# A two-layer encoder trunk: the norm's scale applied behind the matmuls, routing in fewer steps, loads reordered, and two matmul steps moved into the first projection

## The edit

- For the routing and for the gated embedding `h` itself is transposed; `rstd`, one number per token, is multiplied in behind the matmul, in the logits on VectorE, in the tokens' high and low parts, and as the scale of the sigmoid.
- The low part of the tokens is made on VectorE after the choice of experts, no longer on GpSimd.
- The counts take two matmuls in place of eight pairs, over a wider operand `Mall`. The dispatch of k = 0 to 3 is done for token tile 0 as soon as its 0/1 matrix is there. The table `ctl` is made before the last two k. The first expert's gate and up matmuls read `mTs` directly, waiting for one k at a time.
- The identity alone is loaded ahead of z0; the rest of the constants, the feature rows, and the router's weights come behind it.
- Of z1, the steps k = 0 and 1 of tile 0 are multiplied between tile 1's transposes and the wait for their copies.

```diff
 O_BANK = (0, 1)
-DISP_BANK = (6, 7, 0, 1, 2, 3, 4, 6)
+DISP_BANK = (4, 6, 7, 0, 1, 2, 3, 6)
 GU_BANK, H_BANK, Y_BANK = 4, 5, 6
...
                     load(layer, kind)
+                    if layer == 0 and kind == "z0":
+                        sp.dma_start(cst[:, C_TRI:NCONST], const[:, C_TRI:NCONST]).then_inc(loaded["const"], 16)
...
-                pool.wait_ge(*s_th.at(l))
-                nc.gpsimd.tensor_tensor(tok_hl[1], hn[:, :, :], tok_hl[0].bitcast(F32), ALU.subtract).then_inc(s_tl.sem, 1)
                 tile_roots(l, 2)
...
-            act.dma_start(per_part[:, :], by_part).then_inc(loaded["gain"], 16)
-            small = ROWS_ROPE + ROWS_DIFF + ROWS_BIAS
-            act.dma_start(per_feat[:, :], by_feat[0:small].partition_broadcast(P)).then_inc(loaded["small"], 16)
-            act.dma_start(vmf[:, 0:ROWS_LAM], by_feat[small:small + ROWS_LAM].partition_broadcast(P)).then_inc(
-                loaded["small"], 16)
+            gains_ = COLS_GAIN + COLS_NORM
+            act.dma_start(per_part[:, 0:gains_], by_part[:, 0:gains_]).then_inc(loaded["gain"], 16)
+
+            def later_loads():
+
+                small = ROWS_ROPE + ROWS_DIFF + ROWS_BIAS
+                act.dma_start(per_feat[:, :], by_feat[0:small].partition_broadcast(P)).then_inc(loaded["small"], 16)
+                act.dma_start(vmf[:, 0:ROWS_LAM], by_feat[small:small + ROWS_LAM].partition_broadcast(P)).then_inc(
+                    loaded["small"], 16)
+                act.dma_start(per_part[:, gains_:], by_part[:, gains_:]).then_inc(loaded["small"], 16)
...
+            def token_high(l, t):
+                act.wait_ge(*s_rs.at(l, TT + t + 1))
+                act.activation(tok_hl[0][:, t, :], h[:, t, :], ACT.Copy, scale=rstd[:, t:t + 1]).then_inc(s_th.sem, 1)
+
             def evac(l, n_, t):
...
             norm_tile(0, 0)
+            later_loads()
             act.wait_ge(loaded["gain"], 16)
...
                 square(l, 1, 1)
-                norm_tile(l, 1)
                 square(l, 1, 2)
                 evac(l, 2, 0)
+                token_high(l, 0)
                 square(l, 1, 3)
                 evac(l, 2, 1)
-                act.wait_ge(*s_hn1.at(l, 2))
-                act.activation(tok_hl[0], hn[:, :, :], ACT.Copy).then_inc(s_th.sem, 1)
+                token_high(l, 1)
                 act.wait_ge(*s_ra.at(l, 1))
...
                 for k in range(1, KD, 2):
+                    if k == KD - 1:
+                        act.wait_ge(*s_ctl.at(l))
+                        rounds_, before = round_counts(act)
                     act.wait_ge(*s_disp.at(l, k + 1))
...
                                    scale=g_in[:, l, 2, k:k + 1]).then_inc(s_da.sem, 1)
-                act.wait_ge(*s_ctl.at(l))
                 act.wait_ge(*s_dv.at(l))
...
                 act.wait_ge(*s_pad.at(l))
-                rounds_, before = round_counts(act)
...
-                copy_x(0, 0)
                 copy_x(1, 1)
...
                     act.wait_ge(*s_gt.at(l, j + 1))
-                    act.activation(sig[:, j, :], PS[:, j, :], ACT.Sigmoid).then_inc(s_sg.sem, 1)
+                    act.wait_ge(*s_rs.at(l, 2 * TT + j // 2 + 1))
+                    act.activation(sig[:, j, :], PS[:, j, :], ACT.Sigmoid,
+                                   scale=rstd[:, j // 2:j // 2 + 1]).then_inc(s_sg.sem, 1)
...
                 add_out(3)
+                evac(l, 2, 1)
                 mean(l, 1, 1)
-                norm_tile(l, 1)
-                evac(l, 2, 1)
...
-                dve.wait_ge(*s_rl.at(l))
-                link(tt(R["lg"], PS[:, 4, 0:TT * (NG + NE)].rearrange("p (t n) -> p t n", t=TT),
-                        bias[:, l, :].unsqueeze(1).broadcast_to([P, TT, NG + NE]), ALU.add))
+                for t in range(TT):
+                    dve.wait_ge(*s_rl.at(l, t + 1))
+                    dve.wait_ge(*s_rs.at(l, TT + t + 1))
+                    ins = stt(out=rt["lg"][:, t, :], in0=PS[:, 4 + t, 0:NG + NE],
+                              scalar=rstd[:, t:t + 1], in1=bias[:, l, :], op0=ALU.mult, op1=ALU.add)
+                link(ins)
                 lgg, lge = rt["lg"][:, :, 0:NG], rt["lg"][:, :, NG:NG + NE]
...
                 link(tt(R["Mpre"], R["t1"], R["t2"], ALU.add))
-                tt(Mp[:, :], rt["Mpre"][:, 0, :], rt["Mpre"][:, 1, :], ALU.add)
-                tt(R["M"], R["oh1"], R["oh2"], ALU.add).then_inc(s_M.sem, 1)
+                tt(Mall[:, 0::2, :], rt["Mpre"][:, 0:1, :].broadcast_to([P, 2, NE]),
+                   rt["Mpre"][:, 1:2, :].broadcast_to([P, 2, NE]), ALU.add)
+                link(tt(R["M"], R["oh1"], R["oh2"], ALU.add))
+                tt(Mall[:, 1, :], Mall[:, 0, :], rt["M"][:, 0, :], ALU.add)
+                tt(Mall[:, 3, :], rt["M"][:, 0, :], rt["M"][:, 1, :], ALU.add).then_inc(s_M.sem, 1)
+                for t in range(TT):
+                    dve.wait_ge(*s_th.at(l, t + 1))
+                    stt(out=tok_hl[1][:, t, :], in0=h[:, t, :], scalar=rstd[:, t:t + 1],
+                        in1=tok_hl[0][:, t, :].bitcast(F32), op0=ALU.mult, op1=ALU.subtract).then_inc(s_tl.sem, 1)
...
                     link(ts(pdis[:, t, :], iota_slot, slot_of[:, 0, t:t + 1], None, ALU.is_equal))
-                    ins = stt(out=pdis[:, t, :], in0=iota_slot, scalar=slot_of[:, 1, t:t + 1], in1=pdis[:, t, :].bitcast(F32),
-                              op0=ALU.is_equal, op1=ALU.add)
-                ins.then_inc(s_P.sem, 1)
+                    stt(out=pdis[:, t, :], in0=iota_slot, scalar=slot_of[:, 1, t:t + 1], in1=pdis[:, t, :].bitcast(F32),
+                        op0=ALU.is_equal, op1=ALU.add).then_inc(s_P.sem, 1)
...
                 for k in range(0, KD, 2):
+                    if k == 6:
+                        dve.wait_ge(*s_blkT.at(l))
+                        cp(ctl[:, :], PS[0:2, 5, 4 * NE:4 * NE + P]).then_inc(s_ctl.sem, 1)
                     dve.wait_ge(*s_disp.at(l, k + 1))
...
                        ALU.mult).then_inc(s_dv.sem, 1)
-                dve.wait_ge(*s_blkT.at(l))
-                cp(ctl[:, :], PS[0:2, 5, 4 * NE:4 * NE + P]).then_inc(s_ctl.sem, 1)
...
                 add_tokens(1)
-                mean(l, 2, 0)
                 add_tokens(2)
                 add_tokens(3)
-                mean(l, 2, 1)
-                norm_tile(l, 2)
+                mean(l, 2, 0)
                 evac(l, 3, 0)
                 evac(l, 3, 1)
+                mean(l, 2, 1)
...
                     pe.wait_ge(*s_oc.at(l))
+                elif n_ == 0:
+                    pe.wait_ge(*(s_hn1 if t else s_hn0).at(l))
                 else:
-                    pe.wait_ge(*(s_hn1 if t else s_hn0).at(l, (1, None, 2, 3)[n_]))
+                    pe.wait_ge(*s_h.at(l, 4 * (n_ - 2) + 2 * t + 2))
                 for k in range(KD):
...
-            pe.wait_ge(loaded["const"], 16)
+            pe.wait_ge(loaded["ident"], 16)
             for l in range(DEPTH):
...
-                def projection(c, t, b):
+                def projection(c, t, b, ks=range(KD)):
                     n = SPLITS[c][1] - SPLITS[c][0]
                     w = slots(ITEM[l, f"z{c}"], KD, n)
-                    for k in range(KD):
+                    for k in ks:
                         ins = mm(PS[:, b, 0:n], aT[:, k, t * P:(t + 1) * P], w[:, k, :], start=(k == 0),
...
                     arrival(pe, ITEM[l, f"z{c}"])
-                    for t in range(TT):
-                        if c == 0:
-                            if t == 1:
-                                turn_tile(l, 0, hn, 1)
-                            aT_ready(l, 0, t)
-                        ins = projection(c, t, b + t)
+                    if c == 0:
+                        aT_ready(l, 0, 0)
+                        projection(0, 0, b)
+                        turn_tile(l, 0, hn, 1)
+                        arrival(pe, ITEM[l, "z1"])
+                        projection(1, 0, 6, range(2))
+                        aT_ready(l, 0, 1)
+                        ins = projection(0, 1, b + 1)
+                    elif c == 1:
+                        projection(1, 0, b, range(2, KD))
+                        ins = projection(1, 1, b + 1)
+                    else:
+                        for t in range(TT):
+                            ins = projection(c, t, b + t)
                     ins.then_inc(s_z.sem, 1)
...
                     for k in range(KD):
-                        ins = mm(PS[:, 4, t * (NG + NE):(t + 1) * (NG + NE)], aT[:, k, t * P:(t + 1) * P], w_rt[:, l, k, :],
+                        ins = mm(PS[:, 4 + t, 0:NG + NE], aT[:, k, t * P:(t + 1) * P], w_rt[:, l, k, :],
                                  start=(k == 0), stop=(k == KD - 1))
-                    return ins
+                    ins.then_inc(s_rl.sem, 1)
...
                 out_part(1, 0)
-                turn_tile(l, 2, hn, 0)
+                turn_tile(l, 2, h, 0)
                 out_part(1, 1)
...
                 route(0)
-                turn_tile(l, 2, hn, 1)
```

(92 more changed lines are left out.)

## The program it belongs to

```python
def rms_norm(x, g):
    xf = x.astype(jnp.float32)
    y = xf * lax.rsqrt(jnp.mean(xf * xf, axis=-1, keepdims=True) + EPS)
    return (y * g.astype(jnp.float32)).astype(x.dtype)
...
for i in range(DEPTH):
    a = rms_norm(h, attn_norm[i])
    z = a @ w_in[i]
    c_q, c_kv, k_rope, dq, dk, dv = jnp.split(z, offsets, axis=-1)
    ...
    h = h + jnp.concatenate([o_mla, o_diff], axis=-1) @ w_out[i]
    m = rms_norm(h, ffn_norm[i])
    h = h + hierarchical_moe(m, w_group[i], b_group[i], w_router[i], b_router[i],
                             w_gate[i], w_up[i], w_down[i])
    gate = jax.nn.sigmoid((rms_norm(h, ple_norm[i]) @ w_ple_gate[i]).astype(jnp.float32)).astype(h.dtype)
    h = h + gate * (p[i] @ w_ple_proj[i])
```

## Where the time went without the edit

| what | value |
|---|---|
| median of 3 runs | 931.78 us (931.66 to 932.12) |
| profiled execution | 930.68 us, its span 928.9 us |
| PE busy | 836.8 us (90%) |
| DVE, ACT, POOL busy | 321.3, 263.4, 66.0 us |
| DMA over the span | 243.86 MB, mean 263 GB/s |
| DMA in most of the slices of the experts' stage | 417 to 419 GB/s |
| loads issued at the start: constants; gains and router; feature rows | 928.5; 325.0; 420.0 and 256.0 KB |
| mean granted TensorE clock | 0.953 |

### Its profile

The page is one execution under the profiler, slowest core; times in us unless marked ns, Lnnn a source line. Parts: engine busy times, 40 slices in busy tenths (PEclk is TensorE's granted clock), DMA queues, the critical chain, the costliest instruction groups (busy, mean ns, idle before and its releaser), DMA issues.

```text
span 928.9 us, 13541 instructions
## 1 busy us (share of the span) xinstructions
PE 836.8 (90%) x4710; PEld 472.7 (51%) x4710; DVE 321.3 (35%) x851; ACT 263.4 (28%) x610; POOL 66.0 (7%) x67
## 2 busy tenths in 40 slices
PE   3999989489999999998999899885899999999898
PEld 2445854365555555443444368554555555554443
DVE  0554841552222222223123458217322222222232
ACT  2212631223222232223220246131322223222231
POOL 0333000100000000000032210011000000000000
PEclk9999989589999999998999989895999999999999
DMA  9550000949999999999035200039599999999911
GB/s 341 190 181 1 1 1 21 419 163 406 417 418 418 419 418 418 418 416 387 4 129 200 91 1 1 1 132 417 206 418 417 418 418 417 418 418 418 407 73 46
DMA packets 55634, 243.86 MB, mean 263 GB/s; under 512 B 3888, under 2 KB 6448, under 8 KB 38960
## 3 DMA queue, kind: packets, MB, share of 16 engines
q1 hardware_dynamic: 54896, 242.40, 65.2%
q10 hardware_dynamic: 704, 1.03, 0.3%
HBM read 242.36 MB, written 1.05 MB: 262 GB/s over the span
## 4 chain that ended last, share of the span: by engine, by line
PE 73%; DVE 7%; SPq 7%; DMA 7%; issue 3%; ACT 2%; ACTq 0%; POOL 0%; DVEq 0%; POOLq 0%
PE PS L1711 19%; PE PS L1482 12%; PE PS L1743 10%; PE PS L1647 6%; PE PS L1799 6%; PE PS L1755 6%; PE PS L1456 5%; DMA ring<-in_w_up 5%; SPq L572 4%; PE PS L1693 2%; PE PS L1792 2%; DMA ring<-in_w_in 2%; SPq L576 1%; PE PS L1490 1%; SPq L516 1%
## 5 line engine op out<-in xcount | busy, mean ns | idle before, releaser
L1711 PE MATMUL PS<-ring,aT 128*64 128x256 f32 x2048 | 234.5, 382 | 12.9 <-ACT aT L892 6.8
L1711 PEld LDWEIGHTS PS<-ring,aT 128*64 128x64 f32 x2048 | 147.5, 138 | 116.9 <-issue 46.3
L1743 PE MATMUL PS<-ring,ocat 128*64 128x512 f32 x512 | 126.3, 615 | 0.0
L1482 PE MATMUL PS<-ring,aT 128*128 128x512 f32 (+1 forms) x256 | 109.0, 582 | 11.3 <-issue 4.5
L1381 DVE TENSOR_TENSOR ocat<-ocat,PS 128x128 f32<-128x128 f32 x64 | 18.4, 288 | 208.9 <-ACT ocat L907 205.9
L1755 PE MATMUL PS<-pdt,tok 64*128 64x512 f32 x512 | 77.4, 421 | 7.8 <-DVE tok L1393 7.8
L1482 PEld LDWEIGHTS PS<-ring,aT 128*128 128x128 f32 x256 | 48.3, 193 | 69.2 <-issue 62.1
L897 ACT ACTIVATE pdt<-PS,aT 128x512 fp32r<-128x512 f32 x64 | 44.0, 688 | 117.0 <-PE PS L1743 117.0
L903 ACT ACTIVATE ocat<-PS 128x256 f32<-128x256 f32 x64 | 24.6, 384 | 184.1 <-PE PS L1711 184.1
L1755 PEld LDWEIGHTS PS<-pdt,tok 64*128 64x128 f32 x512 | 43.9, 186 | 38.4 <-issue 23.1
L1390 DVE SCALAR_TENSOR_TENSOR pdt<-PS,aT,pdt 128x512 fp32r<-128x512 f32 x64 | 48.1, 751 | 29.0 <-ACT pdt L897 29.0
(11 more groups left out here) (259 smaller groups left out, 799.0 us busy)
## 6 DMA issues: line engine op xcount, KB each, us to landing
ring<-in_w_gate SPq DMA_DIRECT2D x64, 1024.0 KB, 15.7
ring<-in_w_up SPq DMA_DIRECT2D x64, 1024.0 KB, 17.7
ring<-in_w_down SPq DMA_DIRECT2D x64, 1024.0 KB, 18.1
ring<-in_w_in SPq DMA_DIRECT2D x6, 2048.0 KB, 14.2
ring<-in_w_out SPq DMA_DIRECT2D x4, 2048.0 KB, 8.8
ring<-in_w_ple_gate SPq DMA_DIRECT2D x4, 2048.0 KB, 22.7
ring<-in_w_in SPq DMA_DIRECT2D x2, 1664.0 KB, 17.0
ring<-in_w_ple_proj SPq DMA_DIRECT2D x2, 1024.0 KB, 15.4
```

Of the source, the lines that this page charges most:

```text
L1482: ins = mm(PS[:, b, 0:n], aT[:, k, t * P:(t + 1) * P], w[:, k, :], start=(k == 0), stop=(k == KD - 1))
L1711: ins = mm(PS[half * BLK:(half + 1) * BLK, GU_BANK, 0:FF], xt[:, r % 2, k, :], w[half][:, k, :], start=(k == 0), stop=(k == KD - 1))
L1743: ins = mm(PS[half * BLK:(half + 1) * BLK, Y_BANK, :], hT[:, r % 2, k, :], w[:, k, half * CB:(half + 1) * CB], start=(k == 0), stop=(k == ...
```

## A guess before measuring

The start, each layer's routing and the experts' weight stream behind it set the time. Start and z1's steps (4.4 + 1.2) and routings (7.4 + 5.7) sum to 18.7 us saved: 913.0 us, 80% between 907.5 and 919.5.

## Measured

The edit saved 2.4% of the run time.

The changed kernel takes 909.9 us (907.38 to 910.67, 4 runs), the kernel before 931.95 us (931.66 to 933.26, 4 runs). The ratio is 0.9756 with a 95% interval of 0.9735 to 0.9778: 2.4% faster. The profiled executions differ by 20.0 us of span, 928.9 against 908.9 us.

A forecast was written before the change was run, and what follows sets the result against it.

The forecast's parts named there:

- the routings: Routing of each layer, ahead of the experts' weight stream: 7.4 us less in layer 0 and 5.7 us in layer 1.
- the wait for the scaled tile: Routing, each layer: tile 1's transposes no longer wait for the scaled tile, 1.25 us.
- GpSimd's subtraction: Routing, each layer: VectorE's 2.16 us on eight columns should take 0.15 without GpSimd's 4.50 us subtraction, 2.0 us off.
- the earlier start on token tile 0: Routing, each layer: the dispatch starts about 1.2 us sooner on tile 0.
- VectorE's added steps: Routing, each layer: more small VectorE steps cost 0.35 us.
- The start of the stream: Experts' stage: the weight stream starts when the first expert's matmuls free their regions; the routing's saving moves the end equally.
- From the dispatch to the first expert and the places: Routing's end: shorter gap and faster first expert, limited by places matmuls waiting for VectorE to 3.1 and 1.4 us.
- Fewer count matmuls against low parts on VectorE: Routing, each layer: fewer count matmuls are traded for the low parts on VectorE, about even.
- The loads: Start: with 1.8 MB less ahead of z0, the first projection's first matmul comes near 12.8 us.
- the case in which the forecast had the kernel slower: z1 many microseconds late, TensorE's clock low in both dispatches, low parts delaying the slots: about 934 us, chance 0.02.
- The two steps in the gap: Input projection: z1's two steps fill the wait for tile 1's copies, about 1.2 us in each layer.
- The gated embedding: Gated embedding: TensorE is kept busy before and after, so nothing is gained.

## Looking back

### Why the prediction was right, and where its terms were off

The forecast was 913.0 us, between 907.5 and 919.5. Measured were 909.9 us, and 908.92 us when the kernel was run again. The mechanism was the one that was named; several terms had another size. That the total came so near is in part luck: the routings gave 5.0 us more than forecast, and a lower clock in z3's steps (the last column group of the input projection, eight steps for a tile), which no term had, took 3.4 us back in the traced execution.

**Main cause.** The changed kernel is 2.4% faster because each layer gets through its routing sooner: from the first logits to the first places matmul (the matmuls that place tokens, between the first and the second expert) it takes 33.8 us in both layers, where it took 44.35 and 41.33. From there to the last expert the stage, whose chain of waits ends on the weight stream, kept its length (210.7 us against 210.6), so its end moved by the full amount. The routings are 18.1 us, against 20.0 us between the two traces; the start and layer 1's first projection gave 5.5 us more, and z3's steps took 3.4 us back. The forecast was 7.4 + 5.7 = 13.1 us for the routings; its terms as listed add up to 7.2 and 5.5.

Runs that changed single parts account for most of the 18.1 us, over both layers: 5.7 us for the wait for the scaled tile with its clock, 4.0 us for GpSimd's subtraction, 1.6 us for the direct read of the dispatched tokens, and 1.0 us for the fewer count matmuls. Another 1.6 us is the difference of two runs (the earlier start on token tile 0, less VectorE's added steps). What remained between the dispatch and the places, 3.8 us, no run took back; the earlier table and, in layer 0, the clock are the likely causes.

**The start of the stream: named a step too early.** The forecast let the stream start when the first expert's matmuls free their regions. These end 14.6 us sooner in layer 0, but the last expert only 12.9 us, as the places do (13.0): SyncE issues the first load at 190.04 us, but the next one has to wait for the second expert's matmuls and is issued at 197.41. The sum was made up to the places, so the term did not suffer.

**GpSimd's subtraction held up VectorE: right.** The forecast was 2.0 us in each layer. With that subtraction alone moved to VectorE, and all else as before, the stretch from tile 1's logits to the dispatch went from 18.57 to 16.6 us in both layers, and VectorE's row on eight columns from 2.16 to 0.17 us. That kernel as a whole became only 0.2 to 2.9 us faster, as the clock elsewhere differed between the two. The held-up row read two tiles in SBUF; the row ahead of it, a reduction of one tile, took 0.16 us beside GpSimd. That agrees with the Trainium skill, "GPSIMD Engine Reference", section Specifications, which says that GpSimd contends with VectorE's instructions that have two SBUF inputs.

**The wait for the scaled tile: right in the wait, mis-sized by the clock.** The sum took 1.25 us, near the 1.31 us of idle time ahead of tile 1's transposes. With the wait put back alone, it costs 1.48 us, and TensorE's clock with it: tile 1's logits take 3.60 us in both layers, against 2.35 and 3.01 us in the changed kernel. Over these logits in layer 0 the granted clock was 0.50 before and with the wait put back, the level of 1.2 GHz, and 0.79 in the changed kernel, part of them at either level. Up to the places the routing grew by 2.9 and 2.8 us, and the kernel took 914.41 us. The forecast put the clock here at nothing: it named the clock only for the first expert's matmuls. Of the 5.0 us by which the routings went beyond it, 2.7 are tile 1's transposes and logits, 2.1 in layer 0 and 0.6 in layer 1. In layer 0 these transposes went from 1.97 to 1.12 us; as they took 1.16 us with the wait put back, it is not shown that the wait alone makes them slow.

**From the dispatch to the first expert and the places: near, and for a reason that was half right.** The forecast was 3.1 and 1.4 us, measured were 3.8 and 1.6 us (9.07 and 6.88 us became 5.30). VectorE ends the last wait, as forecast. But the direct read of the dispatched tokens is only 0.9 and 0.7 us of it: with the copy put back, 6.19 and 5.97 us remain. The rest is put down to the earlier table and, in layer 0, to the clock (3.67 us for the first expert's matmuls, not 5.36), neither of which was tested alone.

**Fewer count matmuls against low parts on VectorE: taken as even, worth 0.5 us.** With eight matmul pairs again the slots are read 3.79 us after the choice, in place of 3.29. VectorE's low parts and weights now bound this stretch, not the matmuls. The earlier start of the dispatch on tile 0 stood in the sum at 1.2 us, less 0.35 us for VectorE's added steps. No run took it back alone. In the trace tile 0's matrix is ready at 175.80 us and tile 1's at 176.98, 1.18 us apart. From the end of tile 1's logits to the dispatch, the kernel before with only the low part moved has 12.99 us and the changed kernel with eight count pairs 12.19: 0.80 us between them, near the 0.85 of the sum.

**The loads: the first projection's start as forecast, the gain behind it too large.** Near 12.8 us was forecast for the first projection, 12.61 measured. The forecast had it wait for z0's transfer still; in the trace it waits for ScalarE's copies, which end at 12.46 us, so the number is nearer than its reason. By the transposes behind z1 the reordering is worth 2.0 us: with the old order put back these came at 44.08 us, not 42.08. The moved loads and the moved steps take from each other (46.07 us for these transposes with neither, 42.73 with the loads alone), since z1 is wanted at 21.2 us, where before its first step began at 31.8. The forecast let z1 cost half a microsecond; from the start of tile 1's transposes to the next step it is 0.83 us more than with the old loads. The start and the two steps together brought 4.0 us in layer 0, not 4.4. TensorE waited 0.66 us for z1, not the many microseconds of the case in which the forecast had the kernel slower, and the dispatches took 10.2 and 9.6 us against 10.2 and 10.1 before.

**The two steps in the gap: 1.6 us in layer 1, not 1.2.** With them taken out, layer 1's first projection is 28.23 us from the transposes behind z1, with them 26.66. In layer 0 they are worth 0.4 to 1.0 us, by the trace they are compared with.

**The gated embedding: nothing, as forecast.** From layer 0's last expert to layer 1's first projection it is 57.21 us before and 57.17 after.

**What the forecast lacked.** Where the clock falls elsewhere differs between executions of one kernel. z3's eight steps were at 6.94 us in both layers of the trace before and at 8.64 us in both of the trace after, which took 3.4 us from the difference seen. They were at 8.63 and 6.94 us in a second trace of the same changed kernel, slow as well without the moved steps, and slow in both layers (8.64 and 8.63) in the kernel before with only the low part moved. So this loss does not belong to the change. The Trainium skill, "TensorE: Matmul & The Clock Gate", section What's actually happening, says that the number of matmuls at the low clock is "run-variable" at the start of a kernel. Here z3's steps vary at 510 us between two executions of one kernel, and at 67 us between kernels that differ only behind this point (6.94 us before against 8.64 with the low part moved).

### What to carry to other kernels

When a stage is bound by a stream that cannot start before the routing is done, a microsecond saved in the routing counts in full, and can be worth more than its row says if TensorE idles in it, because the light work behind the gap then runs at the low clock (3.60 us for logits that took 1.95 to 3.01 us without the gap). A scale per row can go behind a matmul instead of ahead of it, which takes the root and the scaled copy out of the path. Two ways to use the same idle time, here earlier loads and work moved into the gap, are to be priced together, and a difference of 1 or 2 us is to be read from the stretch that was edited: an unaltered kernel varied by 7 us here.

### What was not expected of the hardware

The eight projection steps of one tile took 6.94 us at a granted clock of 1.00 or 8.63 to 8.64 us at 0.80, for the same instructions of the same kernel, with 2.02 to 2.05 us of idle time on TensorE ahead of them each time. In layer 1's attention the granted clock was 0.54 over 7 us of nearly full TensorE work (6.79 us busy) in the changed kernel, close to the level of 1.2 GHz, 0.53 in 7 us of this attention in the kernel before, and 1.00 at the same point with the first expert's copy put back. What decides in an execution which of the two comes was not found. The times of four executions of the unaltered changed kernel lay between 903.06 and 910.47 us, at mean granted clocks of 0.970 and 0.960. With the first expert's copy put back the four times fell into two pairs 7 us apart, 907.64 and 908.34 us at 0.965, and 915.09 and 915.79 us at 0.956 and 0.957. So totals of four runs cannot price a part of 1 or 2 us, and the traces above, one for each kernel, are of one such execution each.
